# A transformer layer on 8 cores: 16 rows of a matrix-vector product move to GpSimd, the first weight unit is split earlier, the first token tile goes in two pieces, extra products at the start

## The chip, the cores and the metric

The kernel runs on the 8 NeuronCores of one Trainium2 chip. Every core runs the same program on its own tokens, and no core talks to another. The metric is the device time of the slowest core, in microseconds (us). Engines: PE is TensorE (matrix products), PEld its weight load, DVE is VectorE, ACT is ScalarE, POOL is GpSimd, SP is SyncE, which here only issues DMA transfers.

## What is computed

One layer of a diffusion backbone, all in float32 (x is 1024 tokens of 1024 channels, ctx 256 tokens):

```python
mod = silu_c @ ada_w + ada_b                      # 6 vectors of 1024, from one vector c
sh1, s1, g1, sh2, s2, g2 = split(mod, 6)
h  = rmsnorm(x, norm1_g) * (1 + s1) + sh1         # hc: the same for ctx, with c_ctx
z  = h @ w_in                                     # u_pool, q, k, v, gate_pool, gate_na
na   = neighbourhood_attention(...)               # q, k rms-normed and rotated; k, v of ctx too
pool = pool_mixer(u_pool, pool_w, pool_scale)     # means over 2/4/8/16 positions, then a product
merged = sigmoid(gate_pool) * (pool @ w_branch_pool) + sigmoid(gate_na) * (na @ w_branch_na)
x_new = x + g1 * (merged @ w_out)
h2 = rmsnorm(x_new, norm2_g) * (1 + s2) + sh2
out = x_new + g2 * ((relu(h2 @ w1) ** 2) @ w2)
```

## The kernel before, in words

**Tokens.** Each core owns 128 tokens and loads 384 latent tokens (its own and a halo on each side) and the 256 context tokens: `T` = 640, five tiles of 128. `xT` holds them with channels on partitions, in 8 blocks k of 128 channels.

**Weights** come in 112 units of 128x1024 float32 (512 KB), in the order K, Q, V, P (the pooling input; 4 units each), GP and GN (the two gates; 8 each), BP and BN (the branch projections; 4 each), O (w_out; 8) and M (the MLP; 64). SP loads them into a ring `raw` of 11 slots. To keep float32 accuracy each unit is split: ACT copies it rounded into `w_hi` (L845), DVE subtracts and leaves the rest in `w_lo` (L1037), and PE makes three products per tile: hi x hi, hi x lo, lo x hi (L492 to L494). The tokens are split in the same way into `hi_h` (L1115) and `lo_h` (L1117). `split_to(n)` on ACT and DVE stands where in the engine's own order the splits are made; a `w_lo` is what PE waits for before a unit. More slots join the ring: three at unit GP 0, and at `JOIN_ADA`, a unit of the MLP, the four slots of the ring `ada_r`, once all its rows are used.

**Modulation.** The first two vectors (sh1, s1) are needed at once: PE makes them from 16 tiles `ada_t` (`ada1`, L543), and `turn_ada1` and `modulate(k)` turn them into a shift and a gain for block k. The other four (g1, sh2, s2, g2) are made of 32 rows `ada_r` of 128x1024, 8 per vector: the row times one column of `c_silu`, added to `acc`. DVE does this in `sum_to(n)` (L1057; the first row of sh2 and of s2 at L1051), which stands in many places between its other work; each row counts up `ada_r_used`. POOL issues the loads of the rows (`load_r`, L456) into a ring of 4, each after the row before in its slot is used. PE needs rows 8 to 23 (sh2, s2) after the product with w_out, and rows 24 to 31 (g2) near the end of the MLP.

**Start.** ACT squares the 8 blocks of `xT` as they land, DVE adds them up (L1093), PE sums over channels (L560), DVE takes the reciprocal root and scales five diagonal tiles, PE broadcasts them (L566), ACT copies them into `rms_inv` (L868), and DVE normalises block k (L1104). ACT modulates it in two pieces (L875: latent tokens, context tokens), DVE splits it, and PE multiplies (`narrow`). Blocks 0 to 7 go through this one after the other.

**Middle.** After K, Q, V and P come 8 heads of attention in four pairs: `scores` on PE, `soften` on DVE (the maximum, L1216 to L1218), `exponents` on ACT, `turn_probs`, `values`, with the gate units between. POOL computes the pooling windows (`pool_window`, L432 to L445) out of `up`, and loads the attention's `bias`. Then merging, w_out, the second norm and the MLP (units M).

All order is written by hand: each engine has one list, and semaphores tie them.

Of the kernel before, what the change touches and what calls it, by code (L numbers as in the profile page):

```python
# [19 lines left out]
P = 128  # L20
# [3 lines left out]
KD = D // P  # L24
# [25 lines left out]
U_K = 0  # L50
# [3 lines left out]
U_GP = U_P + 4  # L54
# [4 lines left out]
U_M = U_O + KD  # L59
# [4 lines left out]
RAW_RING, HI_RING = 11, 5  # L64
JOIN_H, JOIN_ADA = U_GP, U_M + 44
H_SLOTS, ADA_SLOTS = (11, 12, 13), (14, 15, 16, 17)
# [3 lines left out]
ADA_RING = 4  # L70
# [6 lines left out]
ADA_R = 4 * KD  # L77
R_SUMMED = (0, 0, 1, 3, 5, 7, 8, 9)
R_BEFORE_BIAS, R_BEFORE_MLP = 16, 24

F32 = mybir.dt.float32
# [71 lines left out]
def build_in(nc, a, out, ctx):  # L153
# [135 lines left out]
    def sem(name):  # L289
        return ctx.enter_context(nc.semaphore(name))  # L290
# [126 lines left out]
    def _(pool):  # L417
# [32 lines left out]
        def load_r(n):  # L450

            nonlocal next_r
            while next_r < n:
# [3 lines left out]
                next_r += 1  # L457

        def load_bias(h):
            if h < 4:  # L460
                pool.wait_ge(k_ready, 1)
                pool.wait_ge(q_ready, 1)
            else:
                pool.wait_ge(sm_ready, h - 3)
            pool.dma_start(bias[:, h % 4, :], a["bias"][h]).then_inc(d_bias[h % 4], 16)

        pool.wait_ge(h_done, 1)
        load_r(R_BEFORE_BIAS)
        for h in range(4):
            load_bias(h)  # L470
        load_r(R_BEFORE_MLP)
        pool.wait_ge(d_late, 16)
        for g in range(NG):
            pool_window(g)
            if g == 1:
                load_bias(4)
                load_bias(5)
        load_bias(6)
        load_bias(7)
        pool.wait_ge(merged_done, 2)  # L480
        load_r(ADA_R)


    @block.tensor
    def _(pe):
# [15 lines left out]
        def narrow(u0, tiles, banks, h_wait=False, before=None, after=None, final=True):  # L501

            for i in range(4):
                u = u0 + i
                s, t_hi = slot(u), hi_slot(u)
                for e in range(2):
                    k = 2 * i + e
                    w = slice(e * HALF, (e + 1) * HALF)
                    if before:
                        before(k)  # L510
                    if e == 0:
                        unit_ready(u)
# [54 lines left out]
        last.then_inc(rb_ps, 1)  # L567
        ada1((2,))
        turn_ada1(0)
        ada1((3, 4))  # L570
        turn_ada1(1)
        ada1((5,))

# [194 lines left out]

        pe.wait_ge(ada_r_used, R_BEFORE_MLP)
        pe.wait_ge(g_ready, 2)  # L770
# [59 lines left out]
    def _(act):  # L830
# [33 lines left out]
        act.wait_ge(ms_ready, 1)  # L864
        fn(rt[:, 0:NT], ms[:, 0:NT], ACT.Sqrt).then_inc(root_done, 1)
        copy_row(0)
        act.wait_ge(rb_ps, 1)
        fn(rms_inv[:, :], flat[:, 0:T], ACT.Copy).then_inc(rb_copied, 1)  # L868
        for k in range(KD):
# [7 lines left out]
            if k < KD - 1:  # L877
                copy_row(k + 1)
            if k == 0:
                split_to(U_K + 1)  # L880
            elif k == KD - 2:
                split_to(U_Q + 1)
# [142 lines left out]
    def _(dve):  # L1025
# [77 lines left out]
        def normalise(k):  # L1103
            TT(xT[:, k, :], xT[:, k, :], rms_inv[:, :], ALU.mult).then_inc(xr_done, 1)  # L1104

        dve.wait_ge(rb_copied, 1)
        normalise(0)
        modulate(0)
        for k in range(KD):
            if k + 1 < KD:  # L1110
                normalise(k + 1)
            if k >= 2:
                split_to(U_K + k // 2 + 1)
            dve.wait_ge(h_full, 2 * k + 2)
            V.tensor_copy(hi_h[:, k, :], xT[:, k, :]).then_inc(h_hi_done, 1)  # L1115
            dve.wait_ge(h_hi_done, k + 1)
            TT(lo_h[:, k, :], xT[:, k, :], hi_h[:, k, :].bitcast(F32), ALU.subtract).then_inc(h_done, 1)  # L1117
            if k < KD - 1:
                modulate(k + 1)
            if k == 0:  # L1120
                split_to(U_K + 1)
            elif k >= KD - 2:
                split_to(U_Q + k - (KD - 2) + 1)
            sum_to(R_SUMMED[k])
# [342 lines left out]
```

## Time and profile before

| | us |
|---|---|
| times (median of three) | 338.7, 339.61, 346.65 (339.61) |
| the profiled execution's own time | 340.13 |
| its span on the slowest core (core 4) | 338.2 |
| spans of the 8 cores | 335.2 to 338.2 |
| busy: PE / PEld / DVE / ACT / POOL | 293.1 / 233.5 / 256.7 / 182.3 / 39.3 |

The profiled execution took 340.13 us, 0.5 us more than the median, and its span leaves 1.9 us around it. Busy shares are over the whole span, so they say little about a stage. The weights and rows are 90.37 MB, moved at 267 GB/s in the mean. The stages on core 4: start to 31 us, K to 74, Q, V and P to 123, attention to 192, branches and merging to 203, w_out to 218, MLP to 334.

### The profile page before, as it was taken

The page shows a single profiled execution, that of the slowest core. Times are in us where ns is not written, and L with a number is a line of the kernel's source. Part 1 is how long each engine was busy: PE and PEld are TensorE (multiplying, and loading weights), DVE is VectorE, ACT ScalarE, POOL GpSimd, SP SyncE. Part 2 cuts the span into 40 slices and gives each one's busy share as a digit, 9 for nine tenths or more (in the row PEclk, how much of TensorE's full clock was granted, in tenths as well). Part 3 has the DMA queues.
Part 4 walks back from the last instruction along what each step waited for, and adds up shares of the span by engine and source line. Part 5 has one row for each costly group of instructions (what it writes and reads, how often), then busy time and mean ns, then how long its engine had stood idle before and what let it go on. Part 6 is the DMA issues. An engine that isn't in the chain of part 4 may idle for free.

```text
span 338.2 us, 4184 instructions; the slowest of 8 cores (335.2 to 338.2 us)
## 1 busy us (share of the span) xinstructions
PE 293.1 (87%) x1524; PEld 233.5 (69%) x1524; DVE 256.7 (76%) x375; ACT 182.3 (54%) x246; POOL 39.3 (12%) x72
## 2 busy tenths in 40 slices
PE   0098999899999975568989998979999999999995
PEld 0087888677888963345667754868887788888783
DVE  0627568899999546737568899769999999969741
ACT  5515232467216820165667966757776677677610
POOL 2002011110003117183000001000110000000000
PEclk9999999999999997559999999968888888888887
DMA  7999999999974999834755669898999999999401
GB/s 170 300 359 325 344 295 327 337 335 336 338 238 143 266 312 342 290 110 170 251 176 198 187 171 306 289 335 240 335 320 334 343 346 313 306 342 330 165 0 62
DMA packets 25592, 90.37 MB, mean 267 GB/s; under 512 B 3042, under 2 KB 3170, under 8 KB 25572
## 3 DMA queue, kind: packets, MB, share of 16 engines
q1 hardware_dynamic: 20452, 71.76, 65.6%
q0 software_dynamic: 5120, 18.35, 16.5%
q8 instruction: 12, 0.20, 0.2%
q14 instruction: 8, 0.07, 0.1%
HBM read 89.58 MB, written 0.52 MB: 266 GB/s over the span
## 4 chain that ended last, share of the span: by engine, by line
PE 39%; DVE 37%; DMA 13%; issue 5%; ACT 4%; SPq 1%; ACTq 0%; DVEq 0%
DVE w_lo L1037 15%; DMA ada_r<-in_ada_r 11%; PE ps L492 11%; PE ps L494 10%; PE ps L493 10%; DVE acc L1057 7%; PE ps L543 2%; DMA xT<-in_xT 2%; PE ps L673 1%; DVE xsum L1093 1%; DVE ssq L1133 1%; DVE rope_t L1146 1%; PE ps L804 1%; PE ps L662 1%; ACT w_hi L845 1%
## 5 line engine op out<-in xcount | busy, mean ns | idle before, releaser
L1037 DVE TENSOR_TENSOR w_lo<-raw,w_hi 128x1024 fp32r<-128x1024 f32 x112 | 131.8, 1225 | 8.4 <-ACT w_hi L845 8.3
L845 ACT ACTIVATE w_hi<-raw 128x1024 fp32r<-128x1024 f32 x112 | 115.4, 1058 | 32.2 <-PE ps L494 17.8
L1057 DVE SCALAR_TENSOR_TENSOR acc<-ada_r,c_silu,acc 128x1024 f32<-128x1024 f32 x30 | 38.5, 1285 | 11.3 <-DMA ada_r<-in_ada_r 10.6
L456 POOL DMA_DIRECT2D ada_r<-in_ada_r x32 | 17.2, 539 | 189.9 <-DVE acc L1057 109.3
L492 PE MATMUL ps<-w_hi,hi_h 128*128 128x512 f32 x88 | 35.3, 401 | 2.7 <-DVE lo_h L1117 1.3
L493 PE MATMUL ps<-w_hi,lo_h 128*128 128x512 f32 x88 | 34.3, 390 | 0.0
L494 PE MATMUL ps<-w_lo,hi_h 128*128 128x512 f32 x88 | 34.3, 390 | 0.0
L492 PE MATMUL ps<-w_hi,own_hi 128*128 128x512 f32 x32 | 15.7, 492 | 16.3 <-DVE w_lo L1037 15.6
L492 PE MATMUL ps<-w_hi,h_hi 128*128 128x512 f32 x64 | 28.5, 445 | 1.0 <-issue 1.0
L492 PE MATMUL ps<-w_hi,aT_hi 128*128 128x512 f32 x64 | 28.4, 444 | 0.3 <-DVE w_lo L1037 0.3
L493 PE MATMUL ps<-w_hi,h_lo 128*128 128x512 f32 x64 | 27.9, 436 | 0.0
L494 PE MATMUL ps<-w_lo,h_hi 128*128 128x512 f32 x64 | 27.8, 435 | 0.0
L494 PE MATMUL ps<-w_lo,aT_hi 128*128 128x512 f32 x64 | 27.7, 433 | 0.0
L493 PE MATMUL ps<-w_hi,aT_lo 128*128 128x512 f32 x64 | 27.7, 433 | 0.0
L875 ACT ACTIVATE xT<-xT,mod,gain 128x384 f32<-128x384 f32 (+1 forms) x16 | 9.6, 647 | 23.7 <-DVE gain L1082 23.7
L492 PEld LDWEIGHTS ps<-w_hi,own_hi 128*128 128x128 f32 x32 | 6.7, 211 | 22.1 <-DVE w_lo L1037 19.0
L492 PEld LDWEIGHTS ps<-w_hi,hi_h 128*128 128x128 f32 x88 | 16.5, 188 | 7.9 <-issue 3.6
L943 ACT ACTIVATE prob<-ps,nmax 128x640 f32<-128x640 f32 x8 | 6.4, 795 | 23.7 <-DVE nmax L1218 23.7
L494 PEld LDWEIGHTS ps<-w_lo,hi_h 128*128 128x128 f32 x88 | 16.5, 188 | 3.6
L493 PEld LDWEIGHTS ps<-w_hi,lo_h 128*128 128x128 f32 x88 | 16.5, 188 | 3.1
L560 PE MATMUL ps<-pack,xsum 128*128 128x1 f32 x10 | 2.3, 351 | 17.0 <-DVE xsum L1093 17.0
L492 PEld LDWEIGHTS ps<-w_hi,h_hi 128*128 128x128 f32 x64 | 14.1, 220 | 4.1 <-issue 1.4
(186 smaller groups left out, 510.8 us busy)
## 6 DMA issues: line engine op xcount, KB each, us to landing
raw<-in_units SPq DMA_DIRECT2D x112, 512.0 KB, 10.8
ada_r<-in_ada_r POOLq DMA_DIRECT2D x32, 512.0 KB, 10.5
raw<-in_ada_t SPq DMA_DIRECT2D x8, 512.0 KB, 11.5
ada_t<-in_ada_t SPq DMA_DIRECT2D x8, 512.0 KB, 17.4
xT<-in_xT SPq DMA_DIRECT2D x8, 320.0 KB, 8.0
bias<-in_bias POOLq DMA_DIRECT2D x8, 192.0 KB, 3.8
pack<-in_pack SPq DMA_DIRECT2D x1, 771.0 KB, 33.6
xn<-in_x SPq DMA_DIRECT2D x1, 512.0 KB, 5.5
```

The lines of the kernel that those rows point to most:

```text
L456: pool.dma_start(ada_r[next_r % ADA_RING][:], a["ada_r"][next_r]).then_inc(d_r[next_r % ADA_RING], 16)
L492: mm(o, xh, wh, start=first, stop=False)
L493: mm(o, xl, wh, start=False, stop=False)
L494: return mm(o, xh, wl, start=False, stop=last)
L543: last = mm(bank[ADA_BANKS[k % 3]][r, m * P:(m + 1) * P], c_silu[:, e, :], ada_t[n % T_RING][:, e * P:(e + 1) * P], start=(e < 2), stop=(e ...
L662: mm(bank[2 * n][:, HALF - LAT:HALF], qrT[r, p, :], kT[r, p, 0:LAT], start=True, stop=True)
L673: last = nc.tensor.transpose(flat[:, 4 * HALF + t * P:4 * HALF + (t + 1) * P], prob[:, h % 2, t * P:(t + 1) * P], ident[:, :])
L845: fn(w_hi[hi_slot(split)][:], raw[s][:], ACT.Copy).then_inc(hi_done, 1)
L875: fn(xT[:, k, x], xT[:, k, x], ACT.Identity, bias=mod1[:, k, c:c + 1], scale=gain1[:, k, c:c + 1]).then_inc(h_full, 1)
L943: fn(prob[:, n, :], flat[:, x0:x0 + T], ACT.Exp, bias=nmax[:, n:n + 1], accum_out=den[:, h:h + 1]).then_inc(exp_done, 1)
L1037: TT(w_lo[s][:], raw[s][:], w_hi[hi_slot(split)][:].bitcast(F32), ALU.subtract).then_inc(lo_done, 1)
L1057: ins = STT(out=acc[:, m, :], in0=src, scalar=c_silu[:, k, 0:1], in1=acc[:, m, :], op0=ALU.mult, op1=ALU.add)
```

## The change

There are four edits.

1. **Rows.** Rows 16 to 31 of `ada_r` are no longer added by DVE. POOL adds them (`add_row`): a product in place, then a sum into `acc`. They are loaded later: rows 16 to 19 behind the second pooling window, the rest one by one as POOL uses the rows. DVE keeps rows 0 to 15, `load_r` begins after the third block of tokens is split instead of the first, and `R_SUMMED` puts the first rows one block later. `JOIN_ADA` moves from MLP unit 44 to 28.
2. **First unit.** K unit 0 is split by ACT and DVE before the broadcast of the norm, instead of after block 0.
3. **First tile in pieces.** Block 0 is split in two pieces, latent tokens first; PE waits for each by itself. Before it, PE takes four `ada1` tiles behind the first turn instead of two, in another order (2, 3 / 4, 5).
4. **Products at the start.** While the squares are added up, PE makes 18 products `ones` x `ident` into PSUM bank 3, which nobody reads, three after each of the sums 1 to 6.

```diff
-JOIN_H, JOIN_ADA = U_GP, U_M + 44
+JOIN_H, JOIN_ADA = U_GP, U_M + 28
-R_SUMMED = (0, 0, 1, 3, 5, 7, 8, 9)
-R_BEFORE_BIAS, R_BEFORE_MLP = 16, 24
+R_SUMMED = (0, 0, 0, 1, 3, 5, 7, 8)
+R_BEFORE_BIAS = 16
...
+        def add_row(r):
+            m, k = r // KD, r % KD
+            pool.wait_ge(d_r[r % ADA_RING], 16 * (r // ADA_RING + 1))
+            src = ada_r[r % ADA_RING][:]
+            if k == 0 and m == SCALE2:
+                ins = G.tensor_scalar(acc[:, m, :], src, c_silu[:, 0, 0:1], None, ALU.mult)
+            else:
+                own.link(G.tensor_scalar(src, src, c_silu[:, k, 0:1], None, ALU.mult))
+                pool.wait_ge(ada_r_used, r)
+                ins = TT(acc[:, m, :], acc[:, m, :], src, ALU.add)
+            ins.then_inc(ada_r_used, 1)
...
-        pool.wait_ge(h_done, 1)
+        pool.wait_ge(h_done, 3)
         load_r(R_BEFORE_BIAS)
         for h in range(4):
             load_bias(h)
-        load_r(R_BEFORE_MLP)
         pool.wait_ge(d_late, 16)
         for g in range(NG):
             pool_window(g)
             if g == 1:
                 load_bias(4)
                 load_bias(5)
+                load_r(R_BEFORE_BIAS + ADA_RING)
         load_bias(6)
         load_bias(7)
-        pool.wait_ge(merged_done, 2)
-        load_r(ADA_R)
+        for r in range(R_BEFORE_BIAS, ADA_R):
+            add_row(r)
+            load_r(min(r + ADA_RING + 1, ADA_R))
...
+        for k in range(1, KD - 1):
+            pe.wait_ge(xsum_done, k)
+            for n in range(3):
+                mm(bank[WARM_BANK][:, 0:P], ones[:, :], ident[:, :], start=True, stop=True)
         pe.wait_ge(xsum_done, KD - 1)
...
-        ada1((2,))
         turn_ada1(0)
-        ada1((3, 4))
+        ada1((2, 3))
         turn_ada1(1)
-        ada1((5,))
+        ada1((4, 5))
...
-        pe.wait_ge(ada_r_used, R_BEFORE_MLP)
+        pe.wait_ge(ada_r_used, GATE2 * KD)
...
-        for n in range(4):
-            split_to(U_GP + n)
-            sum_to(18 + 2 * n)
         split_to(U_GP + 4)
         soften(0)
         soften(1)
...
-            if g < 2:
-                sum_to(R_BEFORE_MLP + 4 * g + 2)
...
-            if g < 2:
-                sum_to(R_BEFORE_MLP + 4 * g + 4)
```

How the instructions stand on DVE at the end of the K stage, from the gain of block 7 to the sums over the squared heads (`ssq`), before and after. `acc<-ada_r` is one row, `w_lo_95` to `w_lo_98` are Q units 0 to 3:

```order
L1082 SCALAR_TENSOR_TENSOR gain_54<-mod_53,pack 128x2
L1037 TENSOR_TENSOR w_lo_95<-raw_77,w_hi_113 128x1024
L1057 SCALAR_TENSOR_TENSOR acc<-ada_r_69,c_silu,acc 128x1024
L1115 CAST hi_h<-xT 128x640
L1117 TENSOR_TENSOR lo_h<-xT,hi_h 128x640
L1037 TENSOR_TENSOR w_lo_96<-raw_78,w_hi_109 128x1024
L1051 TENSOR_SCALAR acc<-ada_r_66,c_silu 128x1024
L1037 TENSOR_TENSOR w_lo_97<-raw_79,w_hi_110 128x1024
L1057 SCALAR_TENSOR_TENSOR acc<-ada_r_67,c_silu,acc 128x1024
L1037 TENSOR_TENSOR w_lo_98<-raw_80,w_hi_111 128x1024
L1133 TENSOR_REDUCE ssq<-sq 128x8 x5
```
```order
L1102 SCALAR_TENSOR_TENSOR gain_54<-mod_53,pack 128x2
L1057 TENSOR_TENSOR w_lo_95<-raw_77,w_hi_113 128x1024
L1077 SCALAR_TENSOR_TENSOR acc<-ada_r_67,c_silu,acc 128x1024
L1077 SCALAR_TENSOR_TENSOR acc<-ada_r_68,c_silu,acc 128x1024
L1143 CAST hi_h<-xT 128x640
L1145 TENSOR_TENSOR lo_h<-xT,hi_h 128x640
L1057 TENSOR_TENSOR w_lo_96<-raw_78,w_hi_109 128x1024
L1077 SCALAR_TENSOR_TENSOR acc<-ada_r_69,c_silu,acc 128x1024
L1057 TENSOR_TENSOR w_lo_97<-raw_79,w_hi_110 128x1024
L1071 TENSOR_SCALAR acc<-ada_r_66,c_silu 128x1024
L1077 SCALAR_TENSOR_TENSOR acc<-ada_r_67,c_silu,acc 128x1024
L1057 TENSOR_TENSOR w_lo_98<-raw_80,w_hi_111 128x1024
```

Five rows stand there instead of three: rows 5 to 9 instead of 7 to 9.

DVE between the P units and the first `soften`, where `w_lo_96` to `w_lo_99` are GP units 0 to 3 and L1216 (L1244) is the first instruction of `soften(0)`, before and after:

```order
L1037 TENSOR_TENSOR w_lo_96<-raw_78,w_hi_110 128x1024
L1057 SCALAR_TENSOR_TENSOR acc<-ada_r_68,c_silu,acc 128x1024
L1057 SCALAR_TENSOR_TENSOR acc<-ada_r_69,c_silu,acc 128x1024
L1037 TENSOR_TENSOR w_lo_97<-raw_79,w_hi_111 128x1024
L1057 SCALAR_TENSOR_TENSOR acc<-ada_r_66,c_silu,acc 128x1024
L1057 SCALAR_TENSOR_TENSOR acc<-ada_r_67,c_silu,acc 128x1024
L1037 TENSOR_TENSOR w_lo_98<-raw_80,w_hi_112 128x1024
L1057 SCALAR_TENSOR_TENSOR acc<-ada_r_68,c_silu,acc 128x1024
L1057 SCALAR_TENSOR_TENSOR acc<-ada_r_69,c_silu,acc 128x1024
L1037 TENSOR_TENSOR w_lo_99<-raw_81,w_hi_113 128x1024
L1216 TENSOR_REDUCE cmax<-ps 128x1
```
```order
L1057 TENSOR_TENSOR w_lo_96<-raw_78,w_hi_110 128x1024
L1057 TENSOR_TENSOR w_lo_97<-raw_79,w_hi_111 128x1024
L1057 TENSOR_TENSOR w_lo_98<-raw_80,w_hi_112 128x1024
L1057 TENSOR_TENSOR w_lo_99<-raw_81,w_hi_113 128x1024
L1244 TENSOR_REDUCE cmax<-ps 128x1
```

Eight rows have left this place, two of them ahead of the first row shown.

POOL behind the last window, before (loads alone) and after:

```order
L445 TENSOR_TENSOR dT<-win_155,up_152 128x128
L465 DMA bias<-in_bias 128x384 x2
L456 DMA ada_r_66<-in_ada_r 128x1024
L456 DMA ada_r_67<-in_ada_r 128x1024
```
```order
L447 TENSOR_TENSOR dT<-win_155,up_152 128x128
L480 DMA bias<-in_bias 128x384 x2
L467 TENSOR_SCALAR acc<-ada_r_66,c_silu 128x1024
L458 DMA ada_r_66<-in_ada_r 128x1024
L469 TENSOR_SCALAR ada_r_67<-ada_r_67,c_silu 128x1024
L471 TENSOR_TENSOR acc<-acc,ada_r_67 128x1024
L458 DMA ada_r_67<-in_ada_r 128x1024
L469 TENSOR_SCALAR ada_r_68<-ada_r_68,c_silu 128x1024
```

POOL now has 31 instructions over 1024 elements there (16 products, 15 sums), each row's load behind its sum.

## Rows read from the trace of the kernel before

**Rows 1.** Stretches: PE, PEld, DVE, ACT, POOL busy (us), clock, DMA share, GB/s
```profile
79.50:122.80 43.30, 43.25 (x244) 38.17 (x244) 36.38 (x69) 19.32 (x29) 6.37 (x12) 1.00 0.83 264
...
128.50:141.00 12.50, 6.96 (x20) 4.08 (x20) 7.85 (x7) 0.00 (x0) 7.42 (x12) 0.68 1.00 337
141.00:153.00 12.00, 8.27 (x24) 6.17 (x26) 5.77 (x13) 6.51 (x10) 8.60 (x15) 0.50 0.38 133
153.00:180.00 27.00, 24.32 (x154) 17.01 (x154) 18.40 (x45) 16.03 (x25) 2.36 (x5) 0.99 0.62 204
...
230.00:328.00 98.00, 97.71 (x385) 80.18 (x384) 87.97 (x84) 66.61 (x73) 2.12 (x4) 0.82 0.88 289
```

**Rows 2.** Timeline of PE, 16 to 31 us: start, length, what, [idle before it]
```profile
17.01 2.27 PE L560 MATMUL ps<-pack,xsum 128*128 128x1 f32 x10 [17.01 <-DVE xsum L1093]
19.21 3.63 PE L543 MATMUL ps<-raw,c_silu 128*32 128x128 f32 x32
22.76 1.88 PE L566 MATMUL ps<-diag,pack 128*128 128x128 f32 x10
...
28.72 1.07 PE L543 MATMUL ps<-ada_t,c_silu 128*32 128x128 f32 x16
30.76 0.47 PE L492 MATMUL ps<-w_hi,hi_h 128*128 128x512 f32 x1 [0.97 <-issue]
```

**Rows 3.** Timeline of DVE, 60 to 80 us
```profile
61.85 1.28 DVE L1057 SCALAR_TENSOR_TENSOR acc<-ada_r,c_silu,acc 128x1024 f32<-128x1024 f32 x1 [1.20 <-DMA ada_r<-in_ada_r]
...
74.18 1.22 DVE L1037 TENSOR_TENSOR w_lo<-raw,w_hi 128x1024 fp32r<-128x1024 f32 x1
75.31 3.05 DVE L1133 TENSOR_REDUCE ssq<-sq 128x8 f32<-128x512 f32 x5
78.28 1.22 DVE L1037 TENSOR_TENSOR w_lo<-raw,w_hi 128x1024 fp32r<-128x1024 f32 x1
```

**Rows 4.** The tile ada_r: how long its 32 loads took to land
```profile
DMA to landing us min/median/max: 5.8/10.5/17.0
```

**Rows 5.** The chain that ended last, 108 to 146 us: start, length, what
```profile
111.96 14.81 DMA ada_r<-in_ada_r
...
128.38 10.86 DMA ada_r<-in_ada_r
...
140.46 1.23 DVE w_lo L1037
```

**Rows 6.** Timelines of PE and DVE, 120 to 160 us
```profile
129.27 0.50 PE L492 MATMUL ps<-w_hi,own_hi 128*128 128x512 f32 x1 [4.59 <-DVE w_lo L1037]
```
```profile
141.59 0.42 DVE L1216 TENSOR_REDUCE cmax<-ps 128x1 f32<-128x256 f32 x1
...
154.44 0.42 DVE L1216 TENSOR_REDUCE cmax<-ps 128x1 f32<-128x256 f32 x1 [4.03 <-PE ps L664]
```

**Rows 7.** Timelines of POOL and DVE: the same instructions alone and beside each other
```profile
0.74 1.84 POOL L423 MEMSET acc<- 128x1024 f32 x2 [0.29 <-POOLq L1459]
...
147.49 1.51 POOL L445 TENSOR_TENSOR dT<-win,up 128x128 f32<-128x128 f32 x1
...
150.38 0.80 POOL L435 TENSOR_TENSOR win<-up 128x368 f32<-128x368 f32 x1
...
153.44 0.41 POOL L442 TENSOR_TENSOR win<-win,pack 128x128 f32<-128x128 f32 x1
153.92 0.48 POOL L445 TENSOR_TENSOR dT<-win,up 128x128 f32<-128x128 f32 x1
```
```profile
147.44 2.64 DVE L1037 TENSOR_TENSOR w_lo<-raw,w_hi 128x1024 fp32r<-128x1024 f32 x2 [3.54 <-ACT w_hi L845]
...
186.90 2.35 DVE L1037 TENSOR_TENSOR w_lo<-raw,w_hi 128x1024 fp32r<-128x1024 f32 x2
```

**Rows 8.** Timeline of DVE, 184 to 212 us
```profile
191.02 5.92 DVE L1037 TENSOR_TENSOR w_lo<-raw,w_hi 128x1024 fp32r<-128x1024 f32 x5
...
205.57 5.76 DVE L1037 TENSOR_TENSOR w_lo<-raw,w_hi 128x1024 fp32r<-128x1024 f32 x5
```

More of the change, by code:

```diff
@@ L312, in build_in @@
     xr_done, h_full, h_hi_done, h_done = sem("xr_done"), sem("h_full"), sem("h_hi_done"), sem("h_done")
+    h_lat_hi, h_lat_done = sem("h_lat_hi"), sem("h_lat_done")
     zsq_done, zsum_done, z_scaled, va_ps = sem("zsq_done"), sem("zsum_done"), sem("z_scaled"), sem("va_ps")
@@ L348, in build_in @@
     SSQ_BANK = 2
+    WARM_BANK = 3
     ADA_BANKS = (5, 6, 7)
@@ L513, in narrow @@
                     for t, b in zip(tiles, banks):
-                        if h_wait and t == 0:
+                        if h_wait and k == 0 and t == 0:
+                            pe.wait_ge(h_lat_done, 1)
+                        elif h_wait and t == (BLOCKS if k == 0 else 0):
                             pe.wait_ge(h_done, k + 1)
@@ L865, in _ @@
         fn(rt[:, 0:NT], ms[:, 0:NT], ACT.Sqrt).then_inc(root_done, 1)
+        split_to(U_K + 1)
         copy_row(0)
@@ L878, in _ @@
                 copy_row(k + 1)
-            if k == 0:
-                split_to(U_K + 1)
-            elif k == KD - 2:
+            if k == KD - 2:
                 split_to(U_Q + 1)
@@ L1104, in normalise @@
             TT(xT[:, k, :], xT[:, k, :], rms_inv[:, :], ALU.mult).then_inc(xr_done, 1)
+        split_to(U_K + 1)
+        modulate(0)
         dve.wait_ge(rb_copied, 1)
         normalise(0)
-        modulate(0)
         for k in range(KD):
-            if k + 1 < KD:
+            if 1 <= k < KD - 1:
                 normalise(k + 1)
@@ L1113, in _ @@
                 split_to(U_K + k // 2 + 1)
+            if k == 0:
+                x = slice(0, LAT)
+                dve.wait_ge(h_full, 1)
+                V.tensor_copy(hi_h[:, k, x], xT[:, k, x]).then_inc(h_lat_hi, 1)
+                dve.wait_ge(h_lat_hi, 1)
+                TT(lo_h[:, k, x], xT[:, k, x], hi_h[:, k, x].bitcast(F32), ALU.subtract).then_inc(h_lat_done, 1)
+            x = slice(LAT if k == 0 else 0, T)
             dve.wait_ge(h_full, 2 * k + 2)
-            V.tensor_copy(hi_h[:, k, :], xT[:, k, :]).then_inc(h_hi_done, 1)
+            V.tensor_copy(hi_h[:, k, x], xT[:, k, x]).then_inc(h_hi_done, 1)
             dve.wait_ge(h_hi_done, k + 1)
-            TT(lo_h[:, k, :], xT[:, k, :], hi_h[:, k, :].bitcast(F32), ALU.subtract).then_inc(h_done, 1)
+            TT(lo_h[:, k, x], xT[:, k, x], hi_h[:, k, x].bitcast(F32), ALU.subtract).then_inc(h_done, 1)
+            if k == 0:
+                normalise(1)
             if k < KD - 1:
                 modulate(k + 1)
-            if k == 0:
-                split_to(U_K + 1)
-            elif k >= KD - 2:
+            if k >= KD - 2:
                 split_to(U_Q + k - (KD - 2) + 1)
```

## The prediction, made before the run

> **What bounds the kernel now.** I read the stretches first, to see which engine is full in which stage [rows 1]. From 79.5 to 122.8 us PE is busy for 43.25 of 43.30 us: it is the bound, at full clock (1.00, 2.4 GHz). From 128.5 to 153 it is busy for 15.2 of 24.5 us, and its clock falls to 0.68 and 0.50 of full, the lower level of 1.2 GHz; something else is late. From 153 to 180 it is back at 24.3 of 27. From 230 to 328 it is busy for 97.7 of 98 us at 0.82: the MLP is PE's, and DVE with 88.0 has slack. So a gain must come from ahead of 230, and it carries to the end as it is. The chain of waits says what is late from 112 to 141: loads of `ada_r` for 14.81 and 10.86 us [rows 5], on which DVE waits with its rows, and behind the rows stand the `w_lo` of GP units 1 to 3. PE stands still for 4.59 us at 124.7, ahead of the clock's fall, and `soften(0)` starts at 141.59 [rows 6]. Two smaller places: the start, where PE's first product on tokens is at 30.76 [rows 2], and 61.85, where DVE waits 1.20 us for a row [rows 3].
>
> **The start.** PE's products at 19.21 take 113 ns each (3.63 us / 32), those at 28.72 take 67 ns (1.07 / 16), the same form: PE began at 17.01 at the lower clock and rose in the middle of the broadcast at 22.76 [rows 2]. With the 18 new products it works from about 9 us on, and I take it as risen by 17. Then the sums over channels take about half of 2.27 us (-1.1) and the two `ada1` tiles about 1.9 instead of 3.63 (-1.7); the broadcast then waits only for the last diagonal tile, and is itself faster, another -0.6. That is -3.4 at its end. Behind it, PE has two turns (0.6 each) and four `ada1` tiles (1.07 each), 5.5 us, in either kernel; before, from 24.64 to 30.76 were 6.1 us, since the first `w_lo` stood behind block 0. Split earlier, that and the first tile (in pieces) wait for nothing, but ACT's second row copy now comes behind block 0 and costs about as much. I take **-3.3** for edits 2 to 4, with bounds of -3.9 and +0.7: the products raise nothing, and the last three (6 passes at 0.21 us each at the lower clock) end behind the last sum.
>
> **Rows in the K stage.** After block 5's row pair DVE now has rows 5 to 9 ahead of V unit 0 instead of 7 to 9: two more at about 1.25, +2.5 us. They are also later in being loaded. A load takes 10.5 us in the median [rows 4]; row 9 can be asked for when row 5 is used, which I get at 64.8 (the blocks go at PE's pace, 3.3 us earlier than before; row 4's load lets the pair at block 5 end at 58.7; then normalise, split, Q unit 0). It lands at about 74.7; Q unit 3 is split behind it, up to 77.2, then come the five reductions (3.0) and V unit 0, which ended at 79.50 [rows 3] and ends now at 81.3. The wait of 1.20 is gone, but this one of 3.5 has come. So the lead of 3.3 turns into a lag of 1.5: **+4.8**. Bounds: +1.5 if row 9 is there (DVE's work alone), +5.8 if its load takes 11.5. From there to 122.8 PE is the bound and DVE moves with it.
>
> **The rows ahead of the attention.** Gone are eight rows between the P units and `soften(0)`. GP units 0 to 2 then wait for nothing; unit 3's `w_hi` waits for the pooling input as before. PE ends P at 122.8, makes two gate units (12 products; 385 take 98 us at 0.82 of the clock [rows 1], so 0.21 each at full, 2.6 in all) and `scores(0)` (an estimate of 1.4), so `soften(0)` starts at 126.8 instead of 141.59: **-14.8**. Nothing else I see holds it: the tokens' K and V are turned, the bias landed earlier. Next is pair 0: from `soften(0)` to `soften(2)` were 12.85 us [rows 6], at the lower clock. Without the stop of 4.59 us the clock should stay up, and the 8.27 us that PE works from 141 to 153 at half of it [rows 1] become 4.1. Most of that is on the path, some beside ACT's splits: **-3.3** of the 4.1. If the clock falls all the same, 0.
>
> **The sums on POOL.** Their form isn't in the trace. A two-input instruction takes 0.41 us for 128 elements and 0.80 for 368 [rows 7]: 1.6 ns per element, so 1.87 us for 1024. The one-input product lies between a MEMSET of 1024 (0.92) and that; I take 0.95, nearest by its ports. A row is 2.8 us of work and about 0.7 of waits and of issuing its load: 16 rows are 57 us or more. POOL has time: it idles but for the windows. It begins when the windows and the last two bias loads are done, at about 144. PE needs row 23 after w_out, in the new kernel at about 200, by then ten rows are in; row 31 only near the end. Those waits cost nothing, the four ring slots are free in time, and of queues POOL's own alone is held: behind the sums are only its row loads.
>
> But rows 7 show the price. POOL's subtraction takes 0.48 us alone and 1.51 when it comes 0.05 us behind a `w_lo`; the two `w_lo` beside it take 2.64 us instead of 2.35. POOL waited until DVE's instruction was over, then went in ahead of the next, which waited 0.29 us for it. So the engines take turns by whole instructions. The Trainium skill, SBUF — State Buffer, section Who interferes with whom ( "only the shared port pair causes contention, and it's an exclusive lock"), says the same of a DVE instruction with two SBUF inputs beside a POOL one that reads SBUF, and names the one that comes second as fully blocked; the row agrees. The Trainium skill, GPSIMD Engine Reference, section Elementwise — side-by-side cycle accounting, gives 4497 ns for an add of 2048 float32 elements, as an estimate some 2.25 us for 1024; by it the sum below would be about 3 us larger. No row here has an add of that size on POOL.
>
> Each POOL instruction holds what DVE wants for about 0.17 us less than its length: 2.5 us per row, 40 us in all. DVE meets it only where it runs two-input work from SBUF, mostly `w_lo`. Per pair of heads these are four `w_lo` and small ones, of which about 1.6 us falls on the path (the gate units' gaps on PE are under 0.6): 2.5 pairs, +4. From 183 to 197 stand ten `w_lo`, five of them in a row (5.92) [rows 8]; a waiting POOL instruction gets in before each, 1.25 us in the mean, partly hidden behind PE: +6.5. In w_out seven more `w_lo`, five in a row (5.76), and PE's first half follows them one by one: +8. By then four rows are left, enough for it. Together **+18.5**, with bounds of +4 (POOL goes mostly into the gaps; DVE is idle or on PSUM for about half of the attention) and +32 (all 40 but the little that must fall into idle time, or PE's clock falling in w_out, where it would work 0.7 of every 2.4 us).
>
> DVE's ten us of rows taken out of the MLP give nothing: PE is the bound there.
>
> **Sum**: 340.1 - 3.3 + 4.8 - 14.8 - 3.3 + 18.5 = 342.0 for the profiled execution, which lay 0.5 above its median: **341.5**.
>
> **Rivals.** (A) *Weak contention.* The rows fall into DVE's gaps, +4 to +8 in place of +18.5: 328 to 331. For it: DVE idles for 8.6 of 27 us from 153 to 180 [rows 1]. Against it: the runs of `w_lo` at 191 and 205 have no gaps. (B) *DVE becomes the bound through POOL*, slower than before. Place: from the attention to the end of w_out; mechanism: the alternation of rows 7 at 1024 elements; it decides from 21 us of delay on the path on (gains of 16.6 are used up at 16.6, 2% at 23.5). Price with +27 to +32: 350 to 355. (C) *The products don't raise the clock*: +3 on any of these. (D) *The change doesn't do what it says in the K stage*: row 9 is in time, -3.3 on any.
>
> **How the numbers follow.** The forecast's own case, 336 to 347: 0.42. A, with or without C or D: 0.33. B: 0.22; others, such as a new stop in the start, 0.03. The range reaches to A and to the lower part of B: 329 to 352, outside it 0.1 at each end. A measurement of this kernel tells about 2% from no change, so faster is below 332.8, slower above 346.4. Faster: A's, 0.32. Slower: B's and the forecast's upper edge, 0.25. Between: 0.43.
>
> **What would show it.** In the profile after: the products at 19 us at 67 ns each; PE's first token product near 27.5; a wait of DVE for `ada_r` of 2 to 4 us near 72; `soften(0)` near 128; no half clock from 128 to 153; POOL's sums of about 1.9 us, 2 to 3 beside a `w_lo`, from 144 to past 205; `w_lo` with a mean well above 1.225 us there, and the five of w_out in some 11 us. The prediction is wrong if POOL's instructions stay short while `w_lo` stays at 1.2 (then A), or if an instruction over 1024 elements on POOL takes over 3 us (then B).

## The result, and the profile after

| | before | after |
|---|---|---|
| median, us | 340.56 (4 runs) | 356.9 (4 runs) |
| the profiled execution, us | 340.13 | 353.49 |
| its spans on the 8 cores, us | 335.2 to 338.2 | 346.9 to 351.7 |
| busy POOL, slowest core, us | 39.3 | 130.8 |

The ratio is 1.048, with a 95% interval of 1.033 to 1.062: slower by some 16 us, where 341.5 was forecast and 329 to 352 was the range.

The stretches of the slowest core after, core 1 (columns as in [rows 1]):

```profile
83.50:130.00 46.50, 46.41 (x220) 40.65 (x221) 36.91 (x70) 19.47 (x29) 3.18 (x6) 0.81 0.53 178
...
155.00:200.00 45.00, 40.21 (x214) 29.71 (x210) 36.45 (x59) 30.86 (x45) 42.41 (x20) 0.81 0.78 270
200.00:230.00 30.00, 22.39 (x66) 15.09 (x66) 27.53 (x21) 10.68 (x14) 28.00 (x14) 0.71 0.55 181
230.00:254.00 24.00, 16.21 (x68) 13.58 (x67) 21.25 (x26) 10.11 (x17) 23.28 (x11) 0.59 0.72 233
254.00:345.00 91.00, 88.70 (x397) 70.99 (x397) 84.03 (x80) 66.00 (x73) 6.66 (x2) 1.00 0.87 286
```

POOL is full from 155 to 254, and from 200 to 254 DVE is nearly full too while PE stands still for 15.4 us. The groups of POOL's instructions say why it takes so long (count, busy us, mean ns of one):

```profile
L469 POOL TENSOR_SCALAR ada_r<-ada_r,c_silu 128x1024 f32<-128x1024 f32 x15 | 51.9, 3460 | 0.5
L471 POOL TENSOR_TENSOR acc<-acc,ada_r 128x1024 f32<-128x1024 f32 x15 | 38.0, 2535 | 1.3
```

The one-input product takes 3.46 us, not 0.95. A row takes 6.6 us with its waits and its load, and the last is done at 260.7, not near 200. DVE's timeline in w_out and in the second norm, and POOL's beside it:

```profile
212.02 4.54 DVE L1057 TENSOR_TENSOR w_lo<-raw,w_hi 128x1024 fp32r<-128x1024 f32 x2
...
217.08 9.09 DVE L1057 TENSOR_TENSOR w_lo<-raw,w_hi 128x1024 fp32r<-128x1024 f32 x5
...
234.79 2.13 DVE L1318 TENSOR_TENSOR xn<-xn,mtmp 128x512 f32<-128x512 f32 x1
...
239.69 3.23 DVE L1330 TENSOR_SCALAR nx<-xn,rs 128x512 f32<-128x512 f32 x2
...
245.81 2.54 DVE L1342 TENSOR_TENSOR h_lo<-h,h_hi 128x256 fp32r<-128x256 f32 x1
...
251.49 2.75 DVE L1342 TENSOR_TENSOR h_lo<-h,h_hi 128x512 fp32r<-128x512 f32 x1
```
```profile
240.24 2.39 POOL L471 TENSOR_TENSOR acc<-acc,ada_r 128x1024 f32<-128x1024 f32 x1
242.62 3.01 POOL L469 TENSOR_SCALAR ada_r<-ada_r,c_silu 128x1024 f32<-128x1024 f32 x1
245.71 2.35 POOL L471 TENSOR_TENSOR acc<-acc,ada_r 128x1024 f32<-128x1024 f32 x1
```

The five `w_lo` of w_out took 5.76 us before [rows 8]. The same four places of the second norm, before:

```profile
218.55 0.69 DVE L1293 TENSOR_TENSOR xn<-xn,mtmp 128x512 f32<-128x512 f32 x1
...
221.86 0.88 DVE L1305 TENSOR_SCALAR nx<-xn,rs 128x512 f32<-128x512 f32 x2
...
224.85 0.43 DVE L1317 TENSOR_TENSOR h_lo<-h,h_hi 128x256 fp32r<-128x256 f32 x1
...
227.72 0.69 DVE L1317 TENSOR_TENSOR h_lo<-h,h_hi 128x512 fp32r<-128x512 f32 x1
```

`h_lo` at 245.81 ends at 248.35, a moment after POOL's sum ends at 248.06: an instruction of 0.43 us waited out one of 2.35. Over all eight cores 34 `w_lo` start while one of these sums runs, and each takes 3.37 to 3.42 us instead of 1.22; the 178 that start while a product runs take 1.21 to 2.14, 1.40 in the mean.

To compare kernels stage by stage I take fixed points of each core: the ends of the splits `w_lo` of K unit 3, V 0, O 0, O 7, M 3, M 6 and M 63, and the start of `soften(0)`. The median of the 8 cores of each profiled execution, in us:

```
             to K3  K3-V0  V0-soften  soften-O0  O0-O7  O7-M3  M3-M6  M6-M63
before        64.7   14.5       60.7       57.8   11.9   18.2    3.4    91.1
after         61.1   20.4       53.4       67.5   20.0   29.2    6.5    79.6
e1_start      63.8   15.5       61.2       59.1   11.9   17.9    3.4    91.1
e2_rows       64.8   20.2       55.0       67.4   20.0   29.2    6.5    80.3
e3b_noarith   62.5   20.6       48.3       56.7   12.3   18.2    3.4    84.9
e4_spread     63.7   15.4       52.0       66.8   11.9   17.9    3.4    91.1
e5_kstage     64.4   15.0       48.0       65.0   20.0   29.3    6.4    81.9
e6_quarters   62.4   20.4       48.3       59.9   12.9   36.5    4.2   121.4
e7_nowarm     64.7   21.4       48.3       66.6   20.0   29.3    6.5    80.7
e8_eight      65.5   14.5       47.5       70.6   13.4   18.2    3.4    92.1
e9_halves     65.1   15.0       51.9       62.9   15.8   19.5    3.4    92.7
e10_product   62.1   20.4       49.1       62.1   14.5   19.8    3.4    84.9
e11_sum       62.2   20.3       52.0       67.4   19.2   20.0    3.4    85.2
e12_pause     64.9   14.5       47.5       60.9   16.0   19.5    3.8    95.9
```

In some executions a pair of cores has a granted clock of 0.81 from 40 to 80 us on where others have 1.00, and ends 5 to 16 us later; where a median over runs mixes them I go by the stages. In the changed kernel's profile all eight cores have it, from 85 to 95 us on. The stage up to `soften(0)` shows it: without rows on DVE there it takes 47.5 to 49 us at 1.00, 53 to 56 at 0.81.

### The profile page after: what moved, and what is told of

It is laid out like the page before. It is cut to its first block, busy times and chain, and to the rows that moved or that the text cites. A ratio compares the mean times of both kernels' runs of the same rounds, so it can differ in the third digit from the quotient of the medians.

```text
span 351.7 us, 4272 instructions; the slowest of 8 cores (346.9 to 351.7 us)
## 1 busy us (share of the span) xinstructions
PE 303.2 (86%) x1560; PEld 241.6 (69%) x1560; DVE 269.5 (77%) x361; ACT 182.2 (52%) x246; POOL 130.8 (37%) x103
## 3 DMA queue, kind: packets, MB, share of 16 engines
q0 software_dynamic: 5120, 18.35, 15.4%
## 4 chain that ended last, share of the span: by engine, by line
PE 43%; DVE 29%; DMA 19%; ACT 3%; SPq 3%; issue 2%; ACTq 0%; DVEq 0%
DVE w_lo L1057 16%; PE ps L508 12%; PE ps L509 10%; PE ps L510 10%; DMA ada_r<-in_ada_r 9%; DMA raw<-in_units 5%; DMA ada_t<-in_ada_t 5%; DVE h_lo L1342 2%; ACT w_hi L866 1%; DVE acc L1077 1%; PE ps L659 1%; PE ps L660 1%; PE ps L658 1%; DVE naT_hi L1259 1%; PE ps L683 1%
## 5 line engine op out<-in xcount | busy, mean ns | idle before, releaser
L1057 DVE TENSOR_TENSOR w_lo<-raw,w_hi 128x1024 fp32r<-128x1024 f32 x112 | 144.8, 1341 | 19.0 <-ACT w_hi L866 18.8
L469 POOL TENSOR_SCALAR ada_r<-ada_r,c_silu 128x1024 f32<-128x1024 f32 x15 | 51.9, 3460 | 0.5
L508 PE MATMUL ps<-w_hi,hi_h 128*128 128x512 f32 x88 | 37.7, 429 | 7.0 <-DVE w_lo L1057 4.3
L471 POOL TENSOR_TENSOR acc<-acc,ada_r 128x1024 f32<-128x1024 f32 x15 | 38.0, 2535 | 1.3
L510 PE MATMUL ps<-w_lo,hi_h 128*128 128x512 f32 x88 | 36.6, 415 | 0.0
L509 PE MATMUL ps<-w_hi,lo_h 128*128 128x512 f32 x88 | 36.6, 415 | 0.0
L508 PE MATMUL ps<-w_hi,aT_hi 128*128 128x512 f32 x64 | 25.5, 399 | 0.2 <-DVE w_lo L1057 0.2
L509 PE MATMUL ps<-w_hi,aT_lo 128*128 128x512 f32 x64 | 24.9, 389 | 0.0
L510 PE MATMUL ps<-w_lo,aT_hi 128*128 128x512 f32 x64 | 24.9, 389 | 0.0
L1077 DVE SCALAR_TENSOR_TENSOR acc<-ada_r,c_silu,acc 128x1024 f32<-128x1024 f32 x15 | 19.2, 1282 | 6.4 <-DMA ada_r<-in_ada_r 6.2
L508 PE MATMUL ps<-w_hi,own_hi 128*128 128x512 f32 x32 | 15.8, 494 | 7.9 <-DVE w_lo L1057 7.4
## 6 DMA issues: line engine op xcount, KB each, us to landing
raw<-in_units SPq DMA_DIRECT2D x112, 512.0 KB, 11.5
ada_r<-in_ada_r POOLq DMA_DIRECT2D x32, 512.0 KB, 10.5
ada_t<-in_ada_t SPq DMA_DIRECT2D x8, 512.0 KB, 15.4
```

The source lines that it names most:

```text
L469: own.link(G.tensor_scalar(src, src, c_silu[:, k, 0:1], None, ALU.mult))
L471: ins = TT(acc[:, m, :], acc[:, m, :], src, ALU.add)
L508: mm(o, xh, wh, start=first, stop=False)
L509: mm(o, xl, wh, start=False, stop=False)
L510: return mm(o, xh, wl, start=False, stop=last)
L1057: TT(w_lo[s][:], raw[s][:], w_hi[hi_slot(split)][:].bitcast(F32), ALU.subtract).then_inc(lo_done, 1)
```

## The experiments

Each is timed beside the kernel before, in the same batch.

**Edits 2 to 4 alone** (e1_start): rows, loads and `JOIN_ADA` as before.

```
-R_SUMMED = (0, 0, 0, 1, 3, 5, 7, 8)
+R_SUMMED = (0, 0, 1, 3, 5, 7, 8, 9)
...
-        for r in range(R_BEFORE_BIAS, ADA_R):
-            add_row(r)
...
+        for n in range(4):
+            split_to(U_GP + n)
+            sum_to(18 + 2 * n)
```

> Edits 2 to 4 alone on the kernel before: all 32 rows stay on VectorE. Theory (the loss is all in edit 1): the start alone gives the 2.7 us that the changed kernel's third and fourth K units are ahead by, so 340.5 - 2.7 = about 338, a ratio near 0.992, and PE's granted clock stays at 1.00 from 83 to 122 us. Rival (the products at the start, or the earlier start, bring on the 0.81 clock that the changed kernel shows from 83 us): the same 0.81 stands here from about 80 us, the V and P units fall back by 5 to 6 us, and the time is 341 to 344.

Measured: ratio 1.001 (0.989 to 1.012), medians 343.9 and 346.1. Slowest core against slowest core, the start alone gives nothing at the end that this can tell. Among cores of like mean clock it gives 1.5 us (0.895 to 0.92: a median span of 335.0 against 336.5) to 3.0 (0.83 to 0.865: 340.4 against 343.4), so a part of the lead may arrive. On core 0, at 1.00 until 120 us as before, the lead of 2.3 us stands till V 0 (77.2 against 79.5) and is spent on the rows ahead of the attention. DVE there:

```profile
125.58 1.28 DVE L1076 SCALAR_TENSOR_TENSOR acc<-ada_r,c_silu,acc 128x1024 f32<-128x1024 f32 x1 [2.81 <-DMA ada_r<-in_ada_r]
...
138.13 1.28 DVE L1076 SCALAR_TENSOR_TENSOR acc<-ada_r,c_silu,acc 128x1024 f32<-128x1024 f32 x1 [2.11 <-DMA ada_r<-in_ada_r]
...
140.46 0.42 DVE L1243 TENSOR_REDUCE cmax<-ps 128x1 f32<-128x256 f32 x1
```

From 115 us to `soften(0)` it waits 11.2 us for the loads of rows, 9.2 before on the same core, and `soften(0)` starts at 140.46 where before it did at 140.20. Two of the four pairs of cores had 0.81 from 40 us on; the kernel before has such pairs in other executions too, so that the new start brings it on isn't shown.

**Edit 1 alone** (e2_rows): the start as before.

```
-        split_to(U_K + 1)
-        modulate(0)
         dve.wait_ge(rb_copied, 1)
         normalise(0)
+        modulate(0)
...
-            if k >= KD - 2:
+            if k == 0:
+                split_to(U_K + 1)
+            elif k >= KD - 2:
```

> Edit 1 alone on the kernel before: rows 16 to 31 on GpSimd and loaded late, later first rows, start as before. Theory (the loss is all in edit 1): 356.9 + 2.7 = about 359 to 360, a ratio near 1.055, with products of 1024 on POOL of 2.85 to 4.4 us. Rival (the start's edits cost something through the clock): about 353 or less, and the granted clock stays at 1.00 from 83 to 122 us.

Measured: a median of 369.6 us, 354.5 to 371.1 in six runs that mix clocks, so no ratio. By stages it is the changed kernel from V unit 0 on, within 0.7 us in every stage but the one ahead of `soften(0)`. It gives the K stage's price by itself: 20.2 us from K 3 to V 0 instead of 14.5.

**POOL's arithmetic on one column** (e3b_noarith).

```
-                own.link(G.tensor_scalar(src, src, c_silu[:, k, 0:1], None, ALU.mult))
+                own.link(G.tensor_scalar(src[:, 0:1], src[:, 0:1], c_silu[:, k, 0:1], None, ALU.mult))
-                ins = TT(acc[:, m, :], acc[:, m, :], src, ALU.add)
+                ins = TT(acc[:, m, 0:1], acc[:, m, 0:1], src[:, 0:1], ALU.add)
```

> The changed kernel, but POOL's product and sum of rows 17 to 31 work on 1 of the 1024 columns (this leaves 1023 of 1024 columns of these rows' share out; row 16's product stays whole); loads, waits and order stay. Theory (POOL's long instructions delay VectorE from the attention to the MLP's first units): the fourth GP unit is 4 us ahead of before as in the changed kernel, the lag of 30 us that grows from there to the fourth MLP unit is gone, and the time is 332 to 340. Rival (the loss is mostly the row wait of the K stage and the 0.81 clock of the V and P units, about 10 us, the contention under 8): 347 or more.

Measured: 322.2 us against 341.6, ratio 0.950 (0.944 to 0.957). This is the decisive run. The same loads, waits and order without the long instructions are 31 us faster than the changed kernel by the profiled executions (353.49 and 322.15), 35 by the medians of two batches. Its five `w_lo` of w_out:

```profile
196.02 5.97 DVE L1057 TENSOR_TENSOR w_lo<-raw,w_hi 128x1024 fp32r<-128x1024 f32 x5
```

Against it, the changed kernel pays 10.8 us from `soften(0)` to O 0, 7.7 in w_out, 11.0 in the second norm and 3.1 in the first units of the MLP, 32.6 in all, and gets 5.3 back in the rest of the MLP; 5.1 more up to `soften(0)` go with its clock of 0.81. A part of the 10.8 may go with that clock too: in e5_kstage, whose cores have 0.89 to 0.96 from 155 to 200 us instead of 0.79 to 0.81, the stage costs 8.3.

**The K stage's rows as before** (e5_kstage).

```
-R_SUMMED = (0, 0, 0, 1, 3, 5, 7, 8)
+R_SUMMED = (0, 0, 1, 3, 5, 7, 8, 9)
-        pool.wait_ge(h_done, 3)
+        pool.wait_ge(h_done, 1)
```

> The changed kernel with the K stage's rows as before: loads from the first split block on, rows 7 to 9 instead of 5 to 9 at its end. Theory (the wait for row 9 at the fourth Q unit costs what the traces show there, a lag of 6.7 us from the third Q unit to the first V unit against before): the first V unit 5 to 7 us earlier than in the changed kernel, carried to the end: about 351. Rival (the lead runs into something later, as POOL's work is timed by itself or the clock falls earlier for it): 355 to 357, with the lead gone by the second norm.

Measured: 345.5 us against 341.6, ratio 1.018 (1.011 to 1.025), so 3% under the changed kernel's. V unit 0 ends 2.1 us earlier (79.4 against 81.5), less than I gave it, since K 3 is then 3.3 us later. On core 1 PE waits 2.32 us for a load of `in_ada_t` at 45 us; that the earlier row loads are what delays it is likely, not shown. The rest of the gain, 5.4 us ahead of `soften(0)`, came with a clock of 1.00 there, and isn't the K stage's own.

**Four pieces of 256** (e6_quarters).

```
+                for x in parts:
+                    own.done(G.tensor_scalar(src[:, x], src[:, x], c_silu[:, k, 0:1], None, ALU.mult))
```

> The changed kernel with POOL's product and sum of each row in four instructions over 256 columns each, so the same elements in pieces. Theory (the two engines exclude each other for whole instructions, and VectorE waits for the one of POOL that is under way): a split that waits now waits 0.7 us at most instead of up to 2.3, POOL lets VectorE in after every piece, the mean of the split of a weight in the attention and w_out falls from some 2 us to under 1.6, and the time is 348 to 354. Rival (each engine is slowed as long as both are at work, whatever the length of an instruction): no change, 355 to 360.

Measured: 387.0 us, ratio 1.139 (1.131 to 1.147). The total refutes what I expected, the stages don't: the attention costs 3.2 us over the run without arithmetic instead of 10.8, w_out 0.6 instead of 7.7. POOL's groups and PE's waits of core 0 show what came instead:

```profile
L471 POOL TENSOR_SCALAR ada_r<-ada_r,c_silu 128x256 f32<-128x256 f32 x60 | 83.2, 1400 | 0.5
L475 POOL TENSOR_TENSOR acc<-acc,ada_r 128x256 f32<-128x256 f32 x45 | 36.8, 843 | 1.3
```
```profile
PE ps L515 <- DVE w_lo L1064: 42.8, 20, 28.4
PE ps L801 <- POOL acc L478: 13.9, 1, 13.9
```

A row now takes about 9.5 us and the last is done at 299. PE waits 13.9 us for row 23 (L801), then 28.4 us for a split whose weights could not be loaded, since from MLP unit 28 on they need the ring's slots that the rows hold. Small pieces free DVE; the same rows then miss two deadlines.

**No products at the start** (e7_nowarm).

```
-            for n in range(3):
-                mm(bank[WARM_BANK][:, 0:P], ones[:, :], ident[:, :], start=True, stop=True)
```

> The changed kernel without the 18 products at the start. Theory (they bring TensorE's clock up ahead of the broadcast and do nothing else): the first product on tokens 2 to 3 us later, 357 to 360, and the granted clock still 0.81 from about 83 us. Rival (they make the 0.81 stretch come early): the V and P units at 1.00 as before, 5 us less there, 351 to 355.

Measured: 357.5 us, ratio 1.043 (1.030 to 1.056), the changed kernel's within the intervals. K 3 ends at 64.7 instead of 61.1, V 0 at 86.1 instead of 81.5, so the products do raise the clock in time. At the end nothing of it can be told, since here V and P had 1.00 and took 5.1 us less, which isn't their doing: two of the eight cores had 0.81 in this run as well.

**The product alone and the sum alone** (e10_product, e11_sum): each the changed kernel with one of the two changes of e3b_noarith.

> The changed kernel, but POOL's sum of rows 17 to 31 works on 1 of 1024 columns (this leaves 1023 of 1024 columns of these rows out of the result); the product in place stays whole. Theory 1 (any POOL instruction on SBUF holds VectorE's two-input ones, by its length): the products of 3.4 us hold as before, a row takes some 4.5 us, POOL ends near 225, the time is 334 to 342. Theory 2 (only the two-input sum holds VectorE, the one-input product is merely held itself): 323 to 327, with the splits beside the product at 1.22 us.

> The changed kernel, but POOL's product of rows 17 to 31 works on 1 of 1024 columns (this changes 1023 of 1024 columns of these rows' share in the result); the sum stays whole. Theory 1: the sums of 2.5 us hold VectorE, a row takes some 4 us, POOL ends near 218, the time is 332 to 340. Theory 2: all of the delay is the sums', but they are over sooner, 336 to 345. By a third, that the product alone does it, 323 to 327.

Measured: e10_product 0.962 of before (0.957 to 0.966), 331.1 and 331.5 us in its two fastest runs; e11_sum a median of 355.3 in runs that mix clocks, 347.8 at least. By stages from `soften(0)` to O 7 the product costs 7.6 us over e3b_noarith, the sum 17.6, both together 18.5; in the median core POOL ends at 221 and 225, and the second norm costs under 2. So neither theory held in full: the sum does nearly all of the damage in the attention and w_out, the product two fifths of it when alone, and with both POOL is kept at work until 257. Four of e11_sum's cores had 0.81 there; its other four, at 0.92 to 0.94, cost 15.8. The ratio of e10_product compares unlike clocks as well: among cores at a mean of 0.94 to 0.97 the median spans are 326.4 and 334.7, 0.975.

**Rows 16 to 23 moved into the attention on DVE** (e4_spread), on the kernel of e1_start.

```
+            sum_to(17 + 2 * p)
             invert(p)
...
+            sum_to(18 + 2 * p)
             take_values(p)
```

> Edits 2 to 4 with all rows on VectorE and the K stage as before, but rows 16 to 23 moved from the place ahead of the attention into its four pairs, two per pair: one ahead of the reciprocal of the denominators, one ahead of taking the values. Theory (the wait for rows ahead of the attention is worth what I took, 14.8 us, and VectorE has gaps in the pairs): the first softmax about 15 to 17 us earlier than before, up to 6 us given back in the pairs, so 325 to 332. Rival (the clock takes it back: PE works the same columns in less time and the granted clock falls for it in the MLP): the lead of 15 us is there at the first softmax and under 7 us at the end, 334 to 340.

Measured: ratio 1.002 (0.992 to 1.013). The lead of 8.8 us at `soften(0)` (131.1 against 139.9 by the table) is gone by O 0: the stage takes 9.0 us longer, 1.1 for each of the eight rows, which are 1.28 long. DVE's idle time in the pairs was no free room. The median mixes clocks here: on the four cores at 1.00 the lead at `soften(0)` is 13 to 15 us, near the 15 to 17 that were expected, and 3 to 6 of them are left at O 0; the four at 0.81 had 5 to 7 us and lost all.

**Eight rows on POOL, whole, and in two pieces of 512** (e8_eight, e9_halves), on e5_kstage; the other eight as before on DVE in the MLP.

```
+        for r in range(R_BEFORE_BIAS, R_BEFORE_MLP):
+            add_row(r)
+            load_r(min(r + ADA_RING + 1, R_BEFORE_MLP))
```

> A version between the two: the K stage's rows as before, rows 16 to 23 on GpSimd as in the changed kernel, rows 24 to 31 again on VectorE in the MLP, where it has slack. Theory (the loss is where POOL's 105 us of sums lie beside VectorE's path): the eight rows end after some 52 us at about 197, so the attention stays as slow as in the run with the old K stage (the first split of w_out near 194), but w_out takes 12 to 14 us instead of 20, the second norm up to the fourth MLP unit 18 instead of 29 to 30: 324 to 330. Rival (rows back on VectorE in the MLP, or a lower clock of TensorE there, take it back): 335 or more.

> The same with POOL's product and sum in two instructions over 512 columns each. Theory (VectorE waits for the one instruction of POOL under way): the attention loses 4 to 6 us less than with whole instructions, the rows take some 8 us longer in all and row 23 is there before the second norm asks for it: 320 to 326. Rival (row 23 becomes late, as TensorE waited for the rows where the pieces were of 256): 330 or more.

Measured: e8_eight 346.4 us against 344.9, with 326 to 336 on cores at the upper clock and 341 to 346 on the others, and no ratio; e9_halves 340.8 in the median of all runs, with a ratio of 0.977 (0.973 to 0.980) by three of 335.8 to 337.1. w_out and the second norm of e8_eight came as expected, 13.4 and 18.2 us. Its attention did not: 70.6 us, 5.6 over e5_kstage, which stays open. The larger miss stands in the last column: 92 us instead of the 80 to 85 of the runs without rows on DVE. On core 1 of e8_eight PE has the full clock in the MLP and yet idles, mostly for DVE, while ACT waits for the weights' loads:

```profile
230.00:320.00 90.00, 81.57 (x366) 65.10 (x364) 83.13 (x81) 63.95 (x71) 2.11 (x4) 1.00 0.94 304
```
```profile
PE ps L510 <- DVE aT_lo L1374: 4.4, 2, 2.8
PE ps L510 <- DVE w_lo L1059: 1.6, 1, 1.6
ACT w_hi L868 <- DMA raw<-in_units: 21.7, 32, 2.2
```

Two causes lie together: rows on DVE, and less room for the weights, whose ring gets the rows' four slots at MLP unit 44 here and at 28 in the changed kernel and in e3b_noarith. No run separates them.

**All rows on POOL, silent in the second norm** (e12_pause), on e9_halves.

```
+        pool.wait_ge(h2_done, 3)
+        for r in range(R_BEFORE_MLP, ADA_R):
```

> As the run with halves (old K stage, rows 16 to 23 on GpSimd in two pieces), but rows 24 to 31 are on GpSimd too: it waits with them until the tokens behind the second norm are split, so it is silent there; the row ring's slots join the weights at MLP unit 56. Theory (the loss in the second norm comes from POOL working beside it, and VectorE's eight rows in the MLP cost time where TensorE's clock is up): the second norm stays at 18 to 20 us, the MLP from its seventh unit on takes 83 to 86 us instead of 92.7, and the time is 5 to 9 us below the run with halves, about 328 to 332 on cores at the upper clock, a ratio near 0.95 to 0.97. Rival (POOL's sums delay the MLP's splits as they did the attention's, or the slots come too late for the weights): the same stretch takes 92 us or more, and the time is that of the run with halves or above.

Measured: ratio 0.981 (0.978 to 0.985), 338.5 us; its rival. The second norm stays at 19.5, but the MLP takes 95.9. DVE is full there on core 1, and its splits wait for POOL again:

```profile
230.00:320.00 90.00, 80.25 (x345) 61.96 (x344) 89.81 (x70) 62.39 (x70) 68.63 (x33) 0.98 0.95 311
```
```profile
246.84 6.82 DVE L1066 TENSOR_TENSOR w_lo<-raw,w_hi 128x1024 fp32r<-128x1024 f32 x4
...
254.78 2.35 DVE L1066 TENSOR_TENSOR w_lo<-raw,w_hi 128x1024 fp32r<-128x1024 f32 x2
```

By their ratios e9_halves and e12_pause beat the kernel before by 2%, but most of that is clock. Among cores with a mean of 0.94 to 0.97 in the same batches, the median spans are 333.1 us for e9_halves against 334.7, and 334.5 for e12_pause against 335.6; at 0.87 to 0.895 e9_halves has 341.8 against 341.1. That either is better than the kernel before at one clock is not shown.

## Why the prediction was wrong, step by step

By the table the changed kernel lies 15.4 us behind the one before; the terms forecast 1.9.

- **The start, -3.3.** Right in place and size: K 3 ends 3.6 us earlier (2.2 to 2.6 in four runs with the same start and rows), the products at 17.7 us take 61 ns each, and without the 18 products the lead is gone (e7_nowarm). That it carries whole to the end is not shown: alone, at least a part is spent on the rows' loads (e1_start).
- **Rows in the K stage, +4.8.** Right: +5.9, and +5.7 by edit 1 alone. DVE waits 3.64 us for row 9, where 3.5 was worked out:

```profile
77.01 1.28 DVE L1077 SCALAR_TENSOR_TENSOR acc<-ada_r,c_silu,acc 128x1024 f32<-128x1024 f32 x1 [3.64 <-DMA ada_r<-in_ada_r]
```

- **The rows ahead of the attention, -14.8.** About right where the clock is up: 48.3 us instead of 60.7, so -12.4 in the median of cores, of which core 4, from which it was worked out, was the longest (62.1). In the changed kernel's profile it is -7.3: the V and P units, PE's in either kernel, ran at 0.81 instead of 1.00, which no term had.
- **The cold pair, -3.3.** Too large: from `soften(0)` to O 0 the kernel without POOL's arithmetic gains 1.1, at 0.90 to 1.00 of the clock from 120 to 155 us.
- **The sums on POOL, +18.5.** This is the step that failed. Its two local terms came out in size: +10.5 for the attention and the branches (10.8 measured), +8 for w_out (7.7). That is luck in part: per row 2.5 us were to be held, by both instructions; the sum holds a `w_lo` for 2.2 us, the product for 0.2 in the mean, and a row takes twice as long, so that fewer fall there (six or seven were in by 200 us, not ten). The working then said that four rows were left at the end of w_out; six were. That rested on 2.8 us of work per row; it is 6.0, since the one-input product was sized at 0.95 us, near a MEMSET, and takes 2.85 alone and 3.46 in the mean, and the sum takes 2.35 alone, not 1.87. So rows lay beside the second norm and the MLP's first units as well, +11.0 and +3.1, where all of DVE's short instructions are on the path. +18.5 should have been 32.6 by the ledger of e3b_noarith, 27.3 with what the MLP gives back. The upper bound of +32 had the size, but as 40 us of holding time; the instruction that was mis-sized decides. The wrong row was taken: of the two bounds named for the product, a write-only instruction and a two-input sum, the time is beyond the upper one.
- **The MLP, nothing.** Wrong too: from M 6 to M 63 it is 11.5 us shorter, and hid part of the loss. PE is full there in either kernel, at 0.81 before (core 4, first line) and at 1.00 after (core 1, second line), and no term had a change of clock:

```profile
233.00:324.00 91.00, 90.71 (x357) 74.37 (x356) 84.92 (x81) 64.21 (x71) 2.12 (x4) 0.81 0.92 302
...
262.00:341.00 79.00, 78.86 (x357) 63.94 (x357) 74.33 (x73) 60.70 (x68) 0.00 (x0) 1.00 0.92 304
```

At about 1.00 other engines can set the time: 96 us with POOL's rows (e12_pause, DVE full), 92 with DVE's (e8_eight, DVE and the weights' loads together), 85 with none (e3b_noarith).
- **The port rule.** In rows: a `w_lo` that starts beside a sum takes up to 3.42 us, 1.22 and 2.35 less a little overlap, so one waits for the whole of the other, as rows 7 were read. The Trainium skill, SBUF — State Buffer, section Who interferes with whom, says that of DVE instructions with two SBUF inputs and of copies, casts and `tensor_scalar` in their two-port modes; the trace agrees for the sum, and with the second part as well (`nx`, 3.23 us instead of 0.88), but not for the product, which reads SBUF too: of 576 DVE instructions that start beside one on the eight cores, none takes over 0.92 us longer than before, where a product takes 2.85. The measurement decides: the rule of my sum, that a POOL instruction holds for 0.17 us less than its length, fits the sum and not the product. The Trainium skill, GPSIMD Engine Reference, section Elementwise — side-by-side cycle accounting, gives 4497 ns for a sum of 2048, as an estimate 2.25 us for 1024; that was nearer to the 2.35 measured than my 1.87.
- **The rivals.** B came in mechanism and place, from the attention on, with 0.22 of the chances, and with its sign that an instruction of 1024 on POOL takes over 3 us. Its price of 350 to 355 is a little low: it ended at w_out, and the second norm alone cost 11.0. Without POOL's arithmetic the other terms come to 323.0, and 322.2 was measured, but partly by offset: by the table the terms ahead of the MLP came to 9 us of gain instead of 16.6, and the MLP gave 6.2.

## What to carry to other kernels

Moving elementwise work to GpSimd costs twice, by its length there and by every VectorE instruction on a critical path that starts beside it, so first size the very instruction (a one-input product in float32 was three times as long as the nearest write-only row), and then ask when the queue of moved work ends and what short, dependent steps lie under it. Cutting the instructions shorter shifts the cost from VectorE's wait to the deadline of the results; check both. And a stage that is TensorE's at one granted clock may wait for VectorE or for loads at the other, so compare stages, and kernels, at one clock.

## What was not expected of the hardware

- POOL's product with a column as its scalar, float32, in place: 2.85 us for 1024 elements alone and up to 4.88 beside `w_lo`, 0.91 for 256, 0.28 for 1. Its sum of two: 2.35 for 1024, 0.73 for 256, 0.19 for 1.
- POOL's instruction on a single column also waits for splits: beside a run of them up to 2.46 us instead of 0.28.
- A two-input DVE instruction of 1.22 us that starts beside POOL's one-input product takes 1.40 in the mean, beside the two-input sum 3.39; no DVE instruction is held by a product for over 0.92 us, by a sum for over 2.21. What sets that difference stays open.
- The granted clock of 0.81 comes by pairs of cores, or on all eight, from 40, 80 or 230 us on; in the changed kernel the MLP, at 0.82 before, had 1.00. What places it wasn't shown.
